# Norm statistics of the next tile ahead of the apply, and LayerNorm operands in PSUM, in an eight-core diffusion backbone

**Profiler page.** One profiled execution on the slowest core, in us unless ns is written; L12 is line 12 of the kernel. 1 busy time (PEld: TensorE's weight loads), 2 busy tenths in 40 slices (PEclk: granted clock), 3 DMA queues, 4 the chain that ended last, 5 costly groups with the idle time before them and its releaser, 6 DMA issues.

```text
span 10109.4 us, 144881 instructions; the slowest of 8 cores (10067.5 to 10109.4 us)
## 1 busy us (share of the span) xinstructions
PE 7846.8 (78%) x50088; PEld 4298.9 (43%) x50088; DVE 4111.1 (41%) x6406; ACT 3200.5 (32%) x5662; POOL 903.4 (9%) x724
## 2 busy tenths in 40 slices
PE   1477777288997887888888787989847777779998
PEld 0355555033444443444345333444425555534443
DVE  0467767312222222222223233343436767643322
ACT  1444445012221232332332212222244444522222
POOL 1122222000000000000000010000002222210000
PEclk9788888588998998999899888999969898889999
DMA  9910000996446997444445999454550000035443
GB/s 162 136 29 12 20 15 12 170 197 182 179 173 203 206 198 187 152 151 152 143 144 175 224 206 194 164 176 160 174 182 25 19 18 21 13 125 179 171 172 125
DMA packets 465099, 1351.10 MB, mean 134 GB/s; under 512 B 111760, under 2 KB 264336, under 8 KB 365840
## 3 DMA queue, kind: packets, MB, share of 16 engines
q1 hardware_dynamic: 264464, 1192.93, 35.9%
q0 software_dynamic: 199936, 148.91, 13.8%
HBM read 1394.98 MB, written 244.58 MB: 162 GB/s over the span
## 4 chain that ended last, share of the span: by engine, by line
PE 66%; DVE 14%; DMA 8%; ACT 5%; issue 4%; another core or an unknown queue 2%; SPq 1%; DVEq 0%; ACTq 0%; POOL 0%; POOLq 0%
PE ps L120 66%; DVE pex L120 5%; DMA ring<-wslots 5%; DVE rd L120 4%; DVE tm L120 2%; DMA xs<-xt 1%; ACT mT L120 1%; DVE ast L120 1%; DMA xt<-xin 1%; ACT rs L120 1%; DMA bst<-nab 1%; SPq L120 1%; ACT sq L120 1%; DVE t L120 1%
## 5 line engine op out<-in xcount | busy, mean ns | idle before, releaser
L120 PE MATMUL ps<-mT,ring 128*128 128x512 bf16 (+3 forms) x9472 | 2018.1, 373 | 264.6 <-ACT mT L120 183.1
L120 PE MATMUL ps<-hT,ring 128*128 128x512 bf16 (+3 forms) x9472 | 1861.2, 359 | 0.0
L120 PEld LDWEIGHTS ps<-mT,ring 128*128 128x128 bf16 x9472 | 946.7, 100 | 1329.9 <-issue 463.6
L120 ACT ACTIVATE pex<-ps 128x512 bf16<-128x512 f32 (+2 forms) x2064 | 1090.3, 537 | 783.3 <-PE ps L120 673.1
L120 PEld LDWEIGHTS ps<-hT,ring 128*128 128x128 bf16 x9472 | 926.6, 98 | 928.5 <-issue 0.4
L120 DVE TENSOR_TENSOR hT<-rl 128x512 bf16<-128x512 f32 (+3 forms) x1184 | 761.1, 643 | 1276.0 <-ACT rl L120 1274.6
L120 ACT ACTIVATE sq<-xt 128x512 bf16<-128x512 f32 (+6 forms) x664 | 354.2, 586 | 2862.1 <-DVE xt L120 1325.6
L120 DVE SCALAR_TENSOR_TENSOR xt<-ps,modv,xt 128x512 f32<-128x512 f32 (+3 forms) x592 | 386.5, 696 | 2052.1 <-PE ps L120 2051.8
L120 ACT ACTIVATE rl<-ps 128x512 f32<-128x512 f32 (+3 forms) x1184 | 659.0, 557 | 1321.5 <-PE ps L120 1304.8
L120 POOL TENSOR_TENSOR pex<-pex,Et 128x640 bf16<-128x640 bf16 (+1 forms) x512 | 727.9, 1422 | 3664.8 <-ACT pex L120 1897.0
L120 PE MATMUL ps<-pex,VG 128*128 128x128 bf16 x7072 | 691.6, 249 | 409.7 <-DVE pex L120 385.1
(11 more groups left out here) (75 smaller groups left out, 4881.7 us busy)
## 6 DMA issues: line engine op xcount, KB each, us to landing
ring<-wslots SPq DMA_DIRECT2D x754, 1024.0 KB, 6.0
ring<-wslots SPq DMA_DIRECT2D x80, 992.0 KB, 6.1
ring<-wslots SPq DMA_DIRECT2D x96, 768.0 KB, 10.6
wslots<-mlp_w POOLq DMA_DIRECT2D x64, 1024.0 KB, 170.8
wslots<-mod_w POOLq DMA_DIRECT2D x48, 1024.0 KB, 101.5
xt<-xin SPq DMA_DIRECT2D x16, 2048.0 KB, 18.8
xt<-xs SPq DMA_DIRECT2D x16, 2048.0 KB, 12.2
xs<-xt SPq DMA_DIRECT2D x16, 1820.0 KB, 9.2
```

The costliest lines, as they stand in the source:

```text
L120: return getattr(e, meth)(**kw)
```

**Timings so far.**

| what | value |
|---|---|
| times | 10141.46 and 10843.96 us |
| profiled execution | 10111.09 us, its span 10109.4 us |
| PE busy | 7846.8 us (78%) |
| DVE busy | 4111.1 us (41%) |
| ACT busy | 3200.5 us (32%) |
| chain that ended last | PE 66%, DVE 14%, DMA 8%, ACT 5% |
| x read from the input, 2048 KB, issue to landing | 18.8 us (median) |
| mean granted clock | 0.881 |

**Computes.**

```python
def rmsnorm(x, g):
    y = xf * lax.rsqrt(jnp.mean(xf * xf, axis=-1, keepdims=True) + EPS)
    return (y * g.astype(jnp.float32)).astype(x.dtype)
def layernorm(x, g, b):          # inside the conformer convolution
    mu = jnp.mean(xf, axis=-1, keepdims=True)
    xc = xf - mu
    var = jnp.mean(xc * xc, axis=-1, keepdims=True)
    y = xc * lax.rsqrt(var + EPS) * g.astype(jnp.float32) + b.astype(jnp.float32)
...
for i in range(DEPTH):
    a_l = modulate(rmsnorm(x, norm1_g[i]), mod_l[:, 0], mod_l[:, 1])
    y_l = mixer(a_l)             # attention, conformer or gated convolution
    x = x + mod_l[:, 2] * y_l
    m_l = modulate(rmsnorm(x, norm2_g[i]), mod_l[:, 3], mod_l[:, 4])
    x = x + mod_l[:, 5] * sq_relu_mlp(m_l, mlp_w1[i], mlp_w2[i])
    # the same for ctx with mod_c
return rmsnorm(x, final_g)
```

**Modification.**

`norm_mod` is split into `norm_stats` (squares, sums, logarithm, exponential) and `norm_apply`. The exponential is now written into the PSUM bank of the sums instead of the SBUF tile `rs`, and the apply reads it there. In the norm stage of the attention layers, `norm_stats` of tile i+1 now stands ahead of `norm_apply` of tile i. In the LayerNorm of the conformer layer the exponential goes to the PSUM bank `s2t`, and the subtraction of the mean becomes a scalar_tensor_tensor that reads the channel sum in `s1t`.

```diff
+        def norm_mod(l, wh, nm, xt, xb, lo, hi, out_fn, out_bufs, st):
+            s_ = norm_stats(xt, xb, lo, hi, st)
+            norm_apply(l, wh, nm, xt, xb, lo, hi, out_fn, out_bufs, st, s_)
...
-            P.op("act", _mk("activation", out=rs[:, r, 0:w], in_=rs[:, r, 0:w], func=AF.Exp, scale=-0.5),
-                 reads=[rsb], writes=[rsb])
+            P.op("act", _mk("activation", out=pt[:, 0:w], in_=rs[:, r, 0:w], func=AF.Exp, scale=-0.5),
+                 reads=[rsb], writes=[pb])
+            return pt, pb
...
                 P.op("dve", _mk("scalar_tensor_tensor", 
                     out=st["tm"][:, s, 0:w], in0=xt[:, kc, lo:hi], scalar=Avec[:, l, wh, nm, kc:kc + 1],
-                    in1=rs[:, r, 0:w], op0=ALU.mult, op1=ALU.mult),
-                     reads=[xb[kc], rsb, b_avec[l]], writes=[st["tmb"][s]])
+                    in1=pt[:, 0:w], op0=ALU.mult, op1=ALU.mult),
+                     reads=[xb[kc], pb, b_avec[l]], writes=[st["tmb"][s]])
...
-                            P.op("act", _mk("activation", out=lnm[:, 2, 0:n], in_=lnm[:, 2, 0:n], func=AF.Exp,
-                                                                  scale=-0.5), reads=[lnmb[2]], writes=[lnmb[2]])
+                            P.op("act", _mk("activation", out=s2t[:, 0:n], in_=lnm[:, 2, 0:n], func=AF.Exp,
+                                                                  scale=-0.5), reads=[lnmb[2]], writes=[s2b])
                             for c in range(DC):
                                 k2 = c % 2
-                                P.op("dve", _mk("tensor_tensor", 
-                                    out=t2[:, k2, 0:n], in0=cvf[:, c, 0:n], in1=lnm[:, 0, 0:n], op=ALU.subtract),
-                                     reads=[cvb[c], lnmb[0]], writes=[t2b[k2]])
...
+                                P.op("dve", _mk("scalar_tensor_tensor",
+                                    out=t2[:, k2, 0:n], in0=s1t[:, 0:n], scalar=-1.0 / D, in1=cvf[:, c, 0:n],
+                                    op0=ALU.mult, op1=ALU.add),
+                                     reads=[cvb[c], s1b], writes=[t2b[k2]])
+                                P.op("dve", _mk("tensor_tensor",
+                                    out=t2[:, k2, 0:n], in0=t2[:, k2, 0:n], in1=s2t[:, 0:n], op=ALU.mult),
+                                     reads=[t2b[k2], s2b], writes=[t2b[k2]])
...
                             if ti + 1 < len(tiles):
                                 load_x((ti + 1) % 2, tiles[ti + 1][1], tiles[ti + 1][2], 0)
-                            norm_mod(l, wh, 0, xts[:, slot], xtb[slot], 0, n,
-                                     lambda kc, c0=c0, n=n: aR[:, kc, c0:c0 + n], aRb[ti], st)
+                            if ti == 0:
+                                pstat = norm_stats(xts[:, slot], xtb[slot], 0, n, st)
+                            cur_stat = pstat
+                            if ti + 1 < len(tiles):
+                                pstat = norm_stats(xts[:, (ti + 1) % 2], xtb[(ti + 1) % 2], 0, tiles[ti + 1][2], st)
+                            norm_apply(l, wh, 0, xts[:, slot], xtb[slot], 0, n,
+                                       lambda kc, c0=c0, n=n: aR[:, kc, c0:c0 + n], aRb[ti], st, cur_stat)
```

More of the change, by code:

```diff
@@ L544, in norm_mod, with norm_stats @@
         def norm_mod(l, wh, nm, xt, xb, lo, hi, out_fn, out_bufs, st):
+            s_ = norm_stats(xt, xb, lo, hi, st)
+            norm_apply(l, wh, nm, xt, xb, lo, hi, out_fn, out_bufs, st, s_)
+        def norm_stats(xt, xb, lo, hi, st):
             w = hi - lo
@@ L560, in norm_mod, with norm_apply @@
                                                 bias=st["epsc"][:, 0:1]), reads=[pb, st["epsb"]], writes=[rsb])
-            P.op("act", _mk("activation", out=rs[:, r, 0:w], in_=rs[:, r, 0:w], func=AF.Exp, scale=-0.5),
-                 reads=[rsb], writes=[rsb])
+            P.op("act", _mk("activation", out=pt[:, 0:w], in_=rs[:, r, 0:w], func=AF.Exp, scale=-0.5),
+                 reads=[rsb], writes=[pb])
+            return pt, pb
+        def norm_apply(l, wh, nm, xt, xb, lo, hi, out_fn, out_bufs, st, s_):
+            pt, pb = s_
+            w = hi - lo
             for kc in range(DC):
@@ L567, in norm_mod @@
                     P.op("dve", _mk("scalar_tensor_tensor",
-                        out=out_fn(kc), in0=xt[:, kc, lo:hi], scalar=V("fg", kc, 1), in1=rs[:, r, 0:w],
-                        op0=ALU.mult, op1=ALU.mult), reads=[xb[kc], rsb, b_vt], writes=[out_bufs[kc]])
+                        out=out_fn(kc), in0=xt[:, kc, lo:hi], scalar=V("fg", kc, 1), in1=pt[:, 0:w],
+                        op0=ALU.mult, op1=ALU.mult), reads=[xb[kc], pb, b_vt], writes=[out_bufs[kc]])
                     continue
@@ L866, in build_program @@
                                  reads=[lnmb[1], st["epsb"]], writes=[lnmb[2]])
-                            P.op("act", _mk("activation", out=lnm[:, 2, 0:n], in_=lnm[:, 2, 0:n], func=AF.Exp,
-                                                                  scale=-0.5), reads=[lnmb[2]], writes=[lnmb[2]])
+                            P.op("act", _mk("activation", out=s2t[:, 0:n], in_=lnm[:, 2, 0:n], func=AF.Exp,
+                                                                  scale=-0.5), reads=[lnmb[2]], writes=[s2b])
                             for c in range(DC):
                                 k2 = c % 2
+                                P.op("dve", _mk("scalar_tensor_tensor",
+                                    out=t2[:, k2, 0:n], in0=s1t[:, 0:n], scalar=-1.0 / D, in1=cvf[:, c, 0:n],
+                                    op0=ALU.mult, op1=ALU.add),
+                                     reads=[cvb[c], s1b], writes=[t2b[k2]])
                                 P.op("dve", _mk("tensor_tensor",
-                                    out=t2[:, k2, 0:n], in0=cvf[:, c, 0:n], in1=lnm[:, 0, 0:n], op=ALU.subtract),
-                                     reads=[cvb[c], lnmb[0]], writes=[t2b[k2]])
-                                P.op("dve", _mk("tensor_tensor",
-                                    out=t2[:, k2, 0:n], in0=t2[:, k2, 0:n], in1=lnm[:, 2, 0:n], op=ALU.mult),
-                                     reads=[t2b[k2], lnmb[2]], writes=[t2b[k2]])
+                                    out=t2[:, k2, 0:n], in0=t2[:, k2, 0:n], in1=s2t[:, 0:n], op=ALU.mult),
+                                     reads=[t2b[k2], s2b], writes=[t2b[k2]])
                                 P.op("act", _mk("activation",
```

**Predicted.** The prediction took ScalarE to bound the norm stages of layers 0 and 3, with loads becoming serial. 10,111 + 42 (layer 3) + 70 (layer 0) is 10,223, with scatter 10,235 us; range 10,185 to 10,295 us.

**After the run.** New time over old: 1.0133, so slower.

The change makes the kernel slower: 1.0133 times the time of the kernel before, 95% interval 1.0085 to 1.0182. Two of its timed runs took 10267.25 and 10289.74 us; the lowest of the kernel before was 10141.46 us.

The account below looks back on a forecast made before the run.

Parts of the forecast that it names:

- What bounds the norm stage: Opening stage of layers 0 and 3: ScalarE is the limit, 13.74 us per tile, with the 8.0 us load under it.
- What the change does there: Norm stage of layers 0 and 3: with two slots of x, load, statistics and apply of a tile become serial.
- The term for layer 3: Norm stage of layer 3: 20.2 us per tile against 13.7, six times, about 3 us for the short tile: +42 us.
- The term for layer 0: Norm stage of layer 0: loads of 16 to 19 us, periods of 28 to 31 us, +60 to +95 us, taken as +70.
- What came back: Ring load of 33.3 us right behind layer 0's norm stage: meets fewer conversions, so up to 20 us may come back.
- The gain that was meant: Norm stage: the wait for the exponential and the first tm is saved, about 1 us per tile.
- PSUM operands and the fused subtraction: Outside the norm stages, including the LayerNorm loop: little moves, within 10 us either way.
- scatter: Whole kernel: allowance for scatter of the unprofiled time, taking the sum of 10,223 us to a forecast of 10,235 us.
- within 2%: Whole kernel: time within 2% of the kernel before, chance 0.95; faster by over 2% 0.01, slower by over 2% 0.04.

**Why the loss was foreseen and its larger half was too small.**

**What bounds the norm stage: right for layer 3.** The forecast said that in the opening stage of layers 0 and 3 ScalarE is the limit and hides the loads of x. In the kernel before, a tile of layer 3 takes 13.74 us and a load 8.0 us, and only the first load is waited for. In layer 0 it holds in part: there three later loads, 68.3 us together, stood in the chain of waits already.

**What the change does there: right, and it is the main cause.** x has two slots. The load of tile i+1 waits for the last read of tile i-1; with the statistics of tile i+1 ahead of the apply of tile i in ScalarE's order, ScalarE waits for that load before it can go on with tile i, and only the end of tile i frees the next slot. Load, statistics and apply run one after another. With the new order alone and no operand in PSUM the stages of layers 0 and 3 took 307.9 and 168.0 us (154.7 and 130.4 before), and a core 10216.8 us in the mean, against 10072.0 us for the kernel before on the same chip. With the PSUM operands alone the stages took 154.6 and 128.9 us and a core 10062.0 us. With the whole change and a third slot for x they took 144.8 and 120.5 us, and a core 10033.2 us: the loss is gone with the wait for the slot, and the change has become a gain of 0.4%.

**The term for layer 3: right.** Forecast were 20.2 us per tile and +42 us; measured were 20.28 us and +41.7 us.

**The term for layer 0: too small; this is the step that failed.** The forecast took loads of 16 to 19 us, a stage longer by 60 to 95 us, and +70 us in all after up to 20 us came back at the weight load behind the stage. What came back was about right: the gap to the first projection fell from 35.6 to 12.3 us. But the stage grew by 156.4 us, so that layer 0 lost 133 us and not 70. The loads that ended in the chain took 17.0, 21.5, 27.1, 29.5, 29.6, 37.2 and, for the half-size last one, 27.9 us; the periods from tile to tile, forecast at 28 to 31 us, were 28.9 us for the first that holds a load and then 33.8 to 49.5 us. The chain of the kernel before had a warning: a load half as large took 30.59 us at 298 us, when the MLP weights were being converted. The median of the input loads (18.8 us), from a kernel whose stage ended at 338 us, was carried to a stage that ends at 493 us; in the changed kernel the DMAs that convert the MLP weights of layer 0 landed from 311 to 488 us, so the later the loads started, the more of them ran beside that traffic. With the MLP conversions held back until the stage was over, loads took 17 to 19 us up to 289 us and 8 to 10 us from then on, and the stage took 205 us. So 106 us of the 311 hang on these conversions. How much of the 156 us lost that is stays open, since the old order was not run without them. The Trainium skill, DMA: Bandwidth & Descriptors, section "Queues, rings and completion order", says that each DMA engine takes turns between the queues with work for it, packet by packet. The trace agrees in kind: while a load of x was waited for, its 1040 packets had 27.7% of the engines' time and 2170 conversion packets 73.0%, though it doesn't show strict turns of one packet each.

**The gain that was meant: right in size.** The forecast gave about 1 us per tile for the hidden wait for the exponential. With the third slot a tile of layer 3 takes 12.9 us (median) instead of 13.74, 0.9 us less.

**PSUM operands and the fused subtraction: right, they move nothing.** The forecast gave them 10 us either way; with them alone a core took 10062.0 us in the mean, 10 us under the kernel before. The mean of the VectorE apply was 700 ns with the exponential in SBUF and 696 ns from PSUM. In the LayerNorm the plain subtraction took 625 ns (median) and the scalar_tensor_tensor that reads the sum in PSUM 626 ns. In both kernels this is one VectorE operation per chunk: what the fused form could save, the separate tile of the mean, is still computed for the variance. On the chip of the experiments layer 1, which has the LayerNorm, took 2333.0 to 2344.7 us on the eight cores with the old LayerNorm (new order alone) and 2334.7 to 2348.0 us with the new one (third slot).

**The time.** Forecast were 10,235 us in a range of 10,185 to 10,295; the measured runs took 10267.25 and 10289.74 us. They are inside the range and above its middle, on the side of the layer 0 term: 10,111 + 42 + 133 is 10,286. The 12 us that the forecast added for scatter hid a part of the 63 us by which the layer 0 term was short, and the width of the range held the rest. The stages account for 133 + 42 = 175 us on the cores compared; the means over the cores differ by 164 us; the ratio of 1.0133 with its interval stands for 86 to 185 us on 10141 us. The forecast of "within 2%" held: a slowdown, but of 1.3%.

**What to carry to other kernels.**

Before work on tile i+1 is put ahead of the rest of tile i on an in-order engine, count the buffers: a prefetch distance of one in the arithmetic needs one more input slot than before and a load issued one tile earlier, or the load that used to be hidden lands in the chain. When a stage gets longer beside background DMA traffic, don't carry its mean transfer time along; look at which traffic runs in the stretch that the stage will newly cover. With both the slot and the earlier load, the same reordering gained 0.9 us per tile here. And moving an operand from SBUF to PSUM, or merging a multiply into a subtraction without taking away an operation, bought nothing here.

**What was not expected of the hardware.**

The same 2 MB load of x from the same input took 8 to 10 us with no conversions in flight, 16 to 22 us beside the conversions of the attention weights, and 27 to 37 us beside those of the MLP weights, although in the last case the queues together moved only some 150 GB/s (2.26 and 2.10 MB in 29 us) while their packets took all of the engines' time (73.0% and 27.7%). With no conversions, the queue of x alone moved 233 GB/s in the 9 us of one load, in 66.5% of the engines' time. The bytes moved don't say how busy the DMA engines are; the share of the engines' time does.
